# Moving the rope of half the index queries from VectorE to GpSimd, and three weight passes of VectorE to later places

## The chip, the cores and the metric

The kernel runs on one core of a Trainium2 chip. The metric is the device time in microseconds of one execution; the median over several executions is what is compared. The engines are TensorE (PE, with its weight loads as PEld), VectorE (DVE), ScalarE (ACT), GpSimd (POOL) and SyncE (SP), which here only issues DMAs. Each engine has its own queue of instructions and works through it strictly in order; semaphores order the engines against each other.

## The reference

256 rows of a 1024-wide state pass through two blocks. The first has a sparse attention layer with a SwiGLU feed-forward, and an HGRN2 layer (a gated linear recurrence in chunks of 64) with another SwiGLU; the second has a block attention layer and a feed-forward with a short convolution. Everything is float32. Two places matter here.

The index part of the sparse attention turns the index queries and keys by position ("rope") and sums over eight heads to score every key for every query; the 64 best keys are then kept:

```python
q_idx = (c_q @ w_iq).reshape(B, T, IDX_HEADS, IDX_DIM)
q_idx = apply_rope(q_idx, cos_i[:, :, None], sin_i[:, :, None])
rel = jax.nn.relu(jnp.einsum('bqhd,bsd->bhqs', qib, k_idx))
score = jnp.einsum('bqh,bhqs->bqs', wb, rel).astype(jnp.float32)
_, sel = lax.top_k(score, topk)
```

The recurrence, whose output is normed per head and gated before the projection:

```python
S = jnp.exp(b_last[..., 0, :])[..., None] * S + jnp.einsum('bhsk,bhsv->bhkv', kc * jnp.exp(b_last - b), vc)
o = rms_norm(o, g_norm) * jax.nn.silu(g.astype(jnp.float32).reshape(B, T, HGRN_HEADS, HGRN_V_DIM))
return o.reshape(B, T, D_MODEL).astype(dt) @ w_o
```

## The kernel before

The weights stream through the chip in units of 128 x 2048 floats. SyncE loads unit u into `raw` (a ring of five slots); ScalarE's `hi(u)` (L592) rounds it into `whi` (a ring of four); VectorE's `lo(u)` (L601), or GpSimd's `lo_unit(u)` (L485), subtracts and leaves the rest in `wlo`, in the slot of `raw`. TensorE then makes each product of three matmuls (`products`, L1798 to L1800: low state by high weight, high state by low weight, high by high), each 512 columns wide. The semaphores `w_hi`, `w_lo` and `w_used` count the units in order, so a unit's low part must be there before TensorE begins with that unit, and SyncE may refill a slot when it is used. The order of all work on each engine is written out by hand, one long program for each engine; `lo(u)` and `hi(u)` calls stand between the other work.

**The index stage.** Unit `U_IQ` = 3 holds the weights of the index queries, `U_UQ` = 4 those of the attention queries. TensorE computes the index queries in two halves of four heads, ScalarE and VectorE copy them from PSUM into `qi` (semaphores `qi_a`, `qi_b`), and a rope in place follows (function `rope`, L357 to L362: four multiplications into the scratch tiles `rt1` to `rt4`, a wait, a subtraction and an addition; all operands lie in SBUF). `qi_r` counts roped halves. VectorE does the index keys (rope, `ki_r`), three small copies (L1390 to L1395), `lo(4)`, the rope of the first half, the copy of one row tile of the second half (L1401) and the rope of the second half. Then it adds the scores of the eight heads, head by head and each in two pieces (L1417 for head 0, L1420 for the others, inputs and output in SBUF), and finds the largest. TensorE transposes `qi` in four events of two heads (L1766). Its queue reads: events 0 and 1 (wait for `qi_r` 1), scores of heads 0 and 1, event 2 (waits for `qi_r` 2), scores of heads 2 and 3, event 3, and so on; after the scores come the attention queries from `U_UQ` (L1798 to L1800 into PG). ScalarE's queue reads: transposes of events 0 and 1, relu of heads 0 and 1 (L807), transposes of event 2, relu of heads 2 and 3, event 3, the others, then `hi(6)` and the copies of the attention queries. GpSimd issues the DMA of the relative distances (L489), waits for the whole score (`iacc` 16), and then does the ropes of the attention keys and queries.

**The HGRN stage.** `U_H` is its first unit, `U_HO` = `U_H` + 16 the first of the output projection. The decay within a chunk is applied in seven levels. For each level i, TensorE multiplies keys by queries (`level(i)`, L2253, L2247), waiting for `lv_x` (the operands have been decayed, `decayed(i - 1)`, L1497 and L1498, VectorE) and for the result of the level before to have been taken out of PSUM: by VectorE up to level 3 (`take`, L1525), by ScalarE for levels 4 to 6 (L885, `lv_copied`). Between levels TensorE works on weight units `U_H + 10` to `U_H + 14`. VectorE's queue carries `lo(U_H + 15)`, `lo(U_H + 16)`, `lo(U_H + 17)` and the gate product `sg` (L1564) between its levels. After the levels come the outputs of the heads, their mean squares (L1583, `mean_squares`), GpSimd's power (L474), the product with the gate (`gated`, L1596), the transposes of events `ho` 0 to 3 (L1766), their high and low parts (ScalarE L641, VectorE `gained_lo`, L1094), and the projection: `down(U_HO)` needs `gained_lo(0)`, `closing` with `U_HO + 1`, `+ 2` and `+ 3` needs `gained_lo(1)`, `(2)` and `(3)`.

Of the kernel before, what the change touches and what calls it, by code (L numbers as in the profile page):

```python
# [140 lines left out]
def build(nc, w, out):  # L141
    ctx = ExitStack()
    with ctx:
# [5 lines left out]
        def S(name):  # L149
            if name not in sems:  # L150
                sems[name] = ctx.enter_context(nc.semaphore(name))
            return sems[name]
# [29 lines left out]
        def flat(ap):  # L182
            return ap.rearrange("p a b -> p (a b)")
# [246 lines left out]
        def _(pool):  # L430
# [60 lines left out]

            pool.wait_ge(S("trig"), 1)
            pool.wait_ge(S("k_in"), 2)
            pool.wait_ge(S("iacc"), 2 * HI)
# [573 lines left out]
        def _(vec):  # L1068
# [3 lines left out]
            def turned(e):  # L1072
                vec.wait_ge(S("t_full"), e + 1)

            def full(u):
                vec.wait_ge(S("w_used"), u + 1)
# [301 lines left out]
            for r in range(RT):  # L1378
# [8 lines left out]
                .then_inc(S("ki_r"), 1)  # L1387

            turned(e + 1)
            ve_.tensor_copy(lbt[:, :], TB[:, (e + 1) % 2, 176:192])  # L1390
# [4 lines left out]
            ve_.memset(relv[0:HQ, T:REL_W], -NEG).then_inc(S("relv"), 1)  # L1395
            lo(4)
            vec.wait_ge(S("ki_r"), 1)
            for f in range(2):
                if f:
                    full(U_IQ)  # L1400
                    ve_.tensor_copy(qi[:, 0, HALF:D], PA[:, 2, :]).then_inc(S("qi_b"), 1)  # L1401
                    vec.wait_ge(S("qi_b"), 1)
                    vec.wait_ge(S("qi_r"), 1)
                vec.wait_ge(S("qi_a"), f + 1)
                q_half = qi[:, :, f * HALF:(f + 1) * HALF].rearrange("p r (g c) -> p r g c", g=HI // 2)
                rope(ve_, link, q_half, HI // 2, ROTI, ROT).then_inc(S("qi_r"), 1)

# [147 lines left out]
            take(1)  # L1555
            lo(U_H + 15)
            decayed(2)
            take(2)
            lo(U_H + 16)
            decayed(3)  # L1560
            take(3)
            decayed(4)
            vec.wait_ge(S("g_sig"), 1)
            link(ve_.tensor_tensor(flat(sg), flat(sg), flat(fT), ALU.mult))  # L1564
            decayed(5)
# [9 lines left out]
            for b in range(2):  # L1575
                vec.wait_ge(S("lv_cross"), b + 1)
                ve_.tensor_copy(flat(aT[:, 2, 4 * b:4 * b + 4, :]), TB[:, b, :]).then_inc(S("aT2"), 1)
            lo(U_H + 17)

# [24 lines left out]
            gated(1, PA[:, 1, :])  # L1604
            gained_lo(0)
            lo(U_HO + 2)
            mean_squares(2)
# [814 lines left out]
```

## Time and profile before

| | before |
|---|---|
| median of 3 runs | 947.39 us (947.38 to 950.95) |
| the profiled execution: its own time | 947.61 us |
| the profiled execution: span, first to last instruction | 945.8 us |
| TensorE busy in it | 917.8 us, 97% |
| granted TensorE clock, mean | 0.997 |

The span is the stretch that the trace covers; the device time also holds 1.8 us around it. A share of 97% for TensorE is a sum over stages; where TensorE stands still is read from the timeline. In a row of the timeline the first number is the start in us from the start of the span, the second how long the row lasts, then engine, line, operation, output and inputs by the program's names, and in square brackets how long the engine was idle before it and who ended that. The tiles of the state (`qi`, `score`, `sg`, `aT` and most others) are all parts of one tensor `work`, so go by the lines.

### The profile page before, as it was taken

What the parts mean: (1) busy time and instruction counts of PE and PEld (TensorE: products, weight loads), DVE (VectorE), ACT (ScalarE), POOL (GpSimd) and SP (SyncE); (2) the same over time, 40 slices, a digit from 0 to 9 for tenths busy, and PEclk for the clock granted to TensorE, in tenths of its full rate; (3) what the DMA queues carried; (4) which work ended last, traced back from release to release, by engine and by line L of the source; (5) the groups of instructions that cost most, each with busy time, mean ns of one, the idle gap of its engine ahead of it and who ended that gap; (6) DMA issues with size and microseconds to landing.
All of it is one profiled execution on the core that took longest, in us unless ns stands there. A gap on an engine that the chain in (4) does not pass through costs nothing.

```text
span 945.8 us, 13781 instructions
## 1 busy us (share of the span) xinstructions
PE 917.8 (97%) x5667; PEld 758.4 (80%) x5667; DVE 587.2 (62%) x916; ACT 458.1 (48%) x609; POOL 155.5 (16%) x128
## 2 busy tenths in 40 slices
PE   7989999999999999899999999999999999999996
PEld 6767788888887997788888888878777788888885
DVE  5874774654648579878646455494323567777775
ACT  5766352434433443543434244345656465564653
POOL 4165300000005400013000000040455201010011
PEclk9999999999999999999999999999999999999998
DMA  9891475556546654246655555548432465555631
GB/s 315 180 169 48 167 225 185 178 183 199 196 150 211 219 156 159 92 134 203 220 179 198 199 179 178 178 163 303 137 132 92 154 217 183 178 178 178 183 128 45
DMA packets 104383, 164.91 MB, mean 174 GB/s; under 512 B 4028, under 2 KB 74731, under 8 KB 104321
## 3 DMA queue, kind: packets, MB, share of 16 engines
q1 hardware_dynamic: 101056, 152.61, 48.9%
q0 software_dynamic: 3264, 11.42, 5.7%
q8 instruction: 45, 0.74, 0.3%
q14 instruction: 18, 0.14, 0.1%
HBM read 159.83 MB, written 4.19 MB: 173 GB/s over the span
## 4 chain that ended last, share of the span: by engine, by line
PE 85%; DVE 8%; ACT 4%; issue 1%; DMA 1%; POOL 1%; DVEq 0%; POOLq 0%; ACTq 0%
PE PG L1798 12%; PE PA L1798 12%; PE PG L1800 12%; PE PG L1799 12%; PE PA L1800 11%; PE PA L1799 11%; DVE wlo L601 2%; ACT whi L592 1%; PE PG L1935 1%; PE TB L2385 1%; DVE work L1525 1%; PE TB L1789 1%; PE TB L2050 1%; PE PA L2202 1%; PE PA L2201 1%
## 5 line engine op out<-in xcount | busy, mean ns | idle before, releaser
L601 DVE TENSOR_TENSOR wlo<-raw,whi 128x2048 fp32r<-128x2048 f32 x124 | 289.9, 2355 | 62.9 <-ACT whi L592 62.9
L592 ACT ACTIVATE whi<-raw 128x2048 fp32r<-128x2048 f32 x142 | 269.3, 1913 | 46.1 <-PE PA L1800 18.5
L1798 PE MATMUL PG<-whi,xlo 128*128 128x512 f32 (+1 forms) x548 | 216.9, 396 | 0.1
L1800 PE MATMUL PG<-whi,xhi 128*128 128x512 f32 (+1 forms) x548 | 212.8, 388 | 0.0
L1799 PE MATMUL PG<-wlo,xhi 128*128 128x512 f32 (+1 forms) x548 | 212.5, 388 | 0.0
L1798 PE MATMUL PA<-whi,xlo 128*128 128x512 f32 (+1 forms) x292 | 117.3, 402 | 3.0 <-DVE xlo L1106 1.3
L1800 PEld LDWEIGHTS PG<-whi,xhi 128*128 128x128 f32 x548 | 102.9, 188 | 21.3
L1798 PEld LDWEIGHTS PG<-whi,xlo 128*128 128x128 f32 x548 | 103.0, 188 | 20.5 <-DVE xlo L1106 0.7
L1799 PEld LDWEIGHTS PG<-wlo,xhi 128*128 128x128 f32 x548 | 103.1, 188 | 19.4
L1800 PE MATMUL PA<-whi,xhi 128*128 128x512 f32 (+1 forms) x292 | 112.6, 386 | 0.0
L1799 PE MATMUL PA<-wlo,xhi 128*128 128x512 f32 (+1 forms) x292 | 112.3, 385 | 0.0
L474 POOL TENSOR_TENSOR rstd<-ve,mhalf 128x1 f32<-128x1 f32 (+1 forms) x19 | 16.3, 865 | 496.1 <-DVE ve L1202 376.4
L485 POOL TENSOR_TENSOR wlo<-raw,whi 128x2048 fp32r<-128x2048 f32 x18 | 83.1, 4617 | 86.9 <-ACT whi L592 47.4
L1798 PE MATMUL PA<-whi,flo 128*128 128x512 f32 x216 | 84.6, 392 | 0.2 <-DVE flo L1702 0.2
L1800 PE MATMUL PA<-whi,fhi 128*128 128x512 f32 x216 | 84.2, 390 | 0.0
L1799 PE MATMUL PA<-wlo,fhi 128*128 128x512 f32 x216 | 84.0, 389 | 0.0
L1278 DVE TENSOR_TENSOR work<-PG,work 128x512 f32<-128x512 f32 x18 | 12.5, 692 | 106.9 <-ACT work L717 106.9
L717 ACT ACTIVATE work<-PG 128x512 f32<-128x512 f32 x18 | 10.8, 600 | 137.3 <-PE PG L1800 137.3
L1798 PEld LDWEIGHTS PA<-whi,xlo 128*128 128x128 f32 x292 | 54.9, 188 | 17.2 <-DVE xlo L1106 2.2
L1800 PEld LDWEIGHTS PA<-whi,xhi 128*128 128x128 f32 x292 | 54.9, 188 | 11.3
L1799 PEld LDWEIGHTS PA<-wlo,xhi 128*128 128x128 f32 x292 | 55.0, 188 | 9.1
L1798 PEld LDWEIGHTS PA<-whi,flo 128*128 128x128 f32 x216 | 40.5, 188 | 9.3 <-DVE flo L1702 1.1
(289 smaller groups left out, 1166.4 us busy)
## 6 DMA issues: line engine op xcount, KB each, us to landing
raw<-in_ffn_w_gate SPq DMA_DIRECT2D x44, 512.0 KB, 4.0
raw<-in_ffn_w_up SPq DMA_DIRECT2D x44, 512.0 KB, 5.0
raw<-in_ffn_w_down SPq DMA_DIRECT2D x22, 1024.0 KB, 4.8
raw<-in_w_up SPq DMA_DIRECT2D x44, 512.0 KB, 4.6
raw<-in_hgrn_w_in SPq DMA_DIRECT2D x16, 1024.0 KB, 5.2
raw<-in_w_qkv SPq DMA_DIRECT2D x12, 1024.0 KB, 5.2
raw<-in_w_down SPq DMA_DIRECT2D x11, 1024.0 KB, 4.8
raw<-in_att_w_o SPq DMA_DIRECT2D x4, 1024.0 KB, 8.4
```

The costliest lines, as they stand in the source:

```text
L474: pool.tensor_tensor(rstd[:, a:a + m], ve[:, a:a + m], mhalf[:, a:a + m], ALU.pow)\
L485: pool.tensor_tensor(wlo[:, s, :], raw[:, s, :], whi[:, g, :].bitcast(F32), ALU.subtract)\
L592: nc.scalar.activation(whi[:, g, 0:n_], raw[:, s, 0:n_], ACT.Copy).then_inc(S("w_hi"), 1)
L601: nc.vector.tensor_tensor(wlo[:, s, 0:n_], raw[:, s, 0:n_], whi[:, g, 0:n_].bitcast(F32), ALU.subtract).then_inc(S("w_lo"), 1)
L717: ac.activation(fe, sums[:, 0:2, 0:FC], ACT.Sigmoid).then_inc(S("gate"), 1)
L1278: link(ve_.tensor_tensor(fh, sums[:, 0:2, 0:FC], fe, ALU.mult))
L1525: ins = ve_.copy_predicated(dst, mk, src)
L1789: last = nc.tensor.transpose(TB[:, e % 2, k * P:(k + 1) * P], rows[:, r, (4 * g + k) * P:(4 * g + k + 1) * P], ident[:, :])
L1798: mm(dst, xl[:, k, rows], whi[:, g, cols], start=first, stop=False)
L1799: mm(dst, xh[:, k, rows], wlo[:, s, cols], start=False, stop=False)
L1800: return mm(dst, xh[:, k, rows], whi[:, g, cols], start=False, stop=last_)
L1935: last = mm(PG[:, c, a:a + n_], qT[rows, p, r * P:(r + 1) * P], keys(p)[rows, 0:n_], start=True, stop=True)
```

## The change

GpSimd ropes the second half of the index queries, ahead of the ropes of the attention keys and queries. VectorE no longer does it; `lo(4)` is cut into four quarters, two ahead of the small copies and two behind the copy of the second half. In the HGRN stage `lo(U_H + 15)` moves from ahead of `decayed(2)` to behind `decayed(4)`; `lo(U_H + 16)` and `lo(U_H + 17)`, which are `lo(U_HO)` and `lo(U_HO + 1)`, move behind `gained_lo(0)`, and the product of the gate moves from between `decayed(4)` and `decayed(5)` to the place where `lo(U_H + 17)` was. TensorE, ScalarE and SyncE keep their programs.

```diff
--- before.py
+++ after.py
@@ -490,6 +490,12 @@
                 .then_inc(S("rel_out"), 16)
 
             pool.wait_ge(S("trig"), 1)
+            pool.wait_ge(S("qi_r"), 1)
+            pool.wait_ge(S("qi_a"), 2)
+            pool.wait_ge(S("qi_b"), 1)
+            rope(pool, link, qi[:, :, HALF:D].rearrange("p r (g c) -> p r g c", g=HI // 2), HI // 2, ROTI, ROT)\
+                .then_inc(S("qi_r"), 1)
+            pool.wait_ge(S("qi_r"), 2)
             pool.wait_ge(S("k_in"), 2)
             pool.wait_ge(S("iacc"), 2 * HI)
             link(rope(pool, link, pin[:, :, C_K:C_K + P].rearrange("p r (g c) -> p r g c", g=2), 2, ROT, 0))
@@ -1386,6 +1392,8 @@
             rope(ve_, link, pin[:, :, C_KI:C_WI].rearrange("p r (g c) -> p r g c", g=1), 1, ROTI, ROT)\
                 .then_inc(S("ki_r"), 1)
 
+            for q in range(2):
+                lo_quarter(4, q)
             turned(e + 1)
             ve_.tensor_copy(lbt[:, :], TB[:, (e + 1) % 2, 176:192])
             ve_.tensor_copy(cw[:, :, :], TB[:, (e + 1) % 2, 0:176].rearrange("p (j c) -> p j c", j=4))\
@@ -1393,17 +1401,14 @@
             vec.wait_ge(S("reldist"), 1)
             ve_.tensor_scalar(relv[0:HQ, 0:T], PG[0:HQ, 0, 0:T], -1.0, None, ALU.mult).then_inc(S("relv"), 1)
             ve_.memset(relv[0:HQ, T:REL_W], -NEG).then_inc(S("relv"), 1)
-            lo(4)
             vec.wait_ge(S("ki_r"), 1)
-            for f in range(2):
-                if f:
-                    full(U_IQ)
-                    ve_.tensor_copy(qi[:, 0, HALF:D], PA[:, 2, :]).then_inc(S("qi_b"), 1)
-                    vec.wait_ge(S("qi_b"), 1)
-                    vec.wait_ge(S("qi_r"), 1)
-                vec.wait_ge(S("qi_a"), f + 1)
-                q_half = qi[:, :, f * HALF:(f + 1) * HALF].rearrange("p r (g c) -> p r g c", g=HI // 2)
-                rope(ve_, link, q_half, HI // 2, ROTI, ROT).then_inc(S("qi_r"), 1)
+            vec.wait_ge(S("qi_a"), 1)
+            rope(ve_, link, qi[:, :, 0:HALF].rearrange("p r (g c) -> p r g c", g=HI // 2), HI // 2, ROTI, ROT)\
+                .then_inc(S("qi_r"), 1)
+            full(U_IQ)
+            ve_.tensor_copy(qi[:, 0, HALF:D], PA[:, 2, :]).then_inc(S("qi_b"), 1)
+            for q in range(2, 4):
+                lo_quarter(4, q)
 
             vec.wait_ge(S("future"), 1)
             for hd in range(HI):
@@ -1553,15 +1558,12 @@
             lo(U_H + 14)
             decayed(1)
             take(1)
-            lo(U_H + 15)
             decayed(2)
             take(2)
-            lo(U_H + 16)
             decayed(3)
             take(3)
             decayed(4)
-            vec.wait_ge(S("g_sig"), 1)
-            link(ve_.tensor_tensor(flat(sg), flat(sg), flat(fT), ALU.mult))
+            lo(U_H + 15)
             decayed(5)
 
             for part in range(2):
@@ -1575,7 +1577,8 @@
             for b in range(2):
                 vec.wait_ge(S("lv_cross"), b + 1)
                 ve_.tensor_copy(flat(aT[:, 2, 4 * b:4 * b + 4, :]), TB[:, b, :]).then_inc(S("aT2"), 1)
-            lo(U_H + 17)
+            vec.wait_ge(S("g_sig"), 1)
+            link(ve_.tensor_tensor(flat(sg), flat(sg), flat(fT), ALU.mult))
 
             def mean_squares(b):
 
@@ -1603,6 +1606,8 @@
             gated(0, PA[:, 0, :])
             gated(1, PA[:, 1, :])
             gained_lo(0)
+            lo(U_HO)
+            lo(U_HO + 1)
             lo(U_HO + 2)
             mean_squares(2)
             mean_squares(3)
```

VectorE in the index stage before, from the end of the first half's rope to the first piece of the score (L362 ends the rope, L1401 copies a row tile of the second half, L357 to L362 are its rope, L1417 is head 0):

```order
L362 TENSOR_TENSOR work<-work 128x2x4x16
L1401 COPY work<-PA 128x512
L357 TENSOR_TENSOR work<-work 128x2x64
L358 TENSOR_TENSOR work<-work 128x2x64
L359 TENSOR_TENSOR work<-work 128x2x64
L360 TENSOR_TENSOR work<-work 128x2x64
L361 TENSOR_TENSOR work<-work 128x2x4x16
L362 TENSOR_TENSOR work<-work 128x2x4x16
L1417 SCALAR_TENSOR_TENSOR work<-work 128x128
L1417 SCALAR_TENSOR_TENSOR work<-work 128x256
```

The same place of the change (L624 is a quarter of `lo(4)`, L1409 the copy, L1422 and L1425 the scores of head 0 and 1):

```order
L362 TENSOR_TENSOR work<-work 128x2x4x16
L1409 COPY work<-PA 128x512
L624 TENSOR_TENSOR wlo<-raw,whi 128x512 x2
L1422 SCALAR_TENSOR_TENSOR work<-work 128x128
L1422 SCALAR_TENSOR_TENSOR work<-work 128x256
L1425 SCALAR_TENSOR_TENSOR work<-work 128x128
L1425 SCALAR_TENSOR_TENSOR work<-work 128x256
```

The six instructions of the rope have left VectorE's queue, and two quarters of the weight pass stand in their place, directly ahead of the scores.

GpSimd before, from the DMA of the relative distances on (L489; the rows behind it are the rope of the attention keys):

```order
L489 DMA rel_scratch<-work 2048x1x384
L357 TENSOR_TENSOR work<-work 128x2x16
L358 TENSOR_TENSOR work<-work 128x2x16
L359 TENSOR_TENSOR work<-work 128x2x16
L360 TENSOR_TENSOR work<-work 128x2x16
L361 TENSOR_TENSOR work<-work 128x2x2x8
L362 TENSOR_TENSOR work<-work 128x2x2x8
L498 COPY work<-work 128x2x64 x4
```

and in the change:

```order
L489 DMA rel_scratch<-work 2048x1x384
L357 TENSOR_TENSOR work<-work 128x2x64
L358 TENSOR_TENSOR work<-work 128x2x64
L359 TENSOR_TENSOR work<-work 128x2x64
L360 TENSOR_TENSOR work<-work 128x2x64
L361 TENSOR_TENSOR work<-work 128x2x4x16
L362 TENSOR_TENSOR work<-work 128x2x4x16
L357 TENSOR_TENSOR work<-work 128x2x16
```

The rope of half the index queries (rows of 2x64 and 2x4x16) now stands ahead of that of the keys.

VectorE at the output projection before, from the gate product of the first heads (L1596) to the low part of event `ho` 1 (the second row of L1094):

```order
L1596 SCALAR_TENSOR_TENSOR work<-PA,rstd,work 128x128 x8
L1094 SCALAR_TENSOR_TENSOR xlo<-TB,work,xhi 128x512
L601 TENSOR_TENSOR wlo<-raw,whi 128x2048
L1583 TENSOR_REDUCE work<-work 128x4
L1586 TENSOR_SCALAR ve<-work 128x4
L1583 TENSOR_REDUCE work<-work 128x4
L1586 TENSOR_SCALAR ve<-work 128x4
L1094 SCALAR_TENSOR_TENSOR xlo<-TB,work,xhi 128x512
```

and in the change (the same lines are L1599 and L1100, the weight pass is L607):

```order
L1599 SCALAR_TENSOR_TENSOR work<-PA,rstd,work 128x128 x8
L1100 SCALAR_TENSOR_TENSOR xlo<-TB,work,xhi 128x512
L607 TENSOR_TENSOR wlo<-raw,whi 128x2048 x3
L1586 TENSOR_REDUCE work<-work 128x4
L1589 TENSOR_SCALAR ve<-work 128x4
L1586 TENSOR_REDUCE work<-work 128x4
L1589 TENSOR_SCALAR ve<-work 128x4
L1100 SCALAR_TENSOR_TENSOR xlo<-TB,work,xhi 128x512
```

Between the low parts of events 0 and 1 there are now three weight passes where there was one.

## Rows read from the trace of the kernel before

**Rows 1.** The page of the profile: its head and the busy time of each engine
```profile
span 945.8 us, 13781 instructions
...
PE 917.8 (97%) x5667; PEld 758.4 (80%) x5667; DVE 587.2 (62%) x916; ACT 458.1 (48%) x609; POOL 155.5 (16%) x128
```

**Rows 2.** The timeline of VectorE, the index stage (start us, us, engine, line)
```profile
31.12 0.17 DVE L1390 COPY lbt<-TB 128x16 f32<-128x16 f32 x1 [1.02 <-PE TB L2110]
...
32.14 2.22 DVE L601 TENSOR_TENSOR wlo<-raw,whi 128x2048 fp32r<-128x2048 f32 x1
...
35.60 0.68 DVE L1401 COPY work<-PA 128x512 f32<-128x512 f32 x1
...
38.70 0.75 DVE L1417 SCALAR_TENSOR_TENSOR work<-work 128x128 f32<-128x128 f32 x2 [0.95 <-ACT work L807]
```

**Rows 3.** The timeline of TensorE, the index stage
```profile
35.74 1.09 PE L1766 MATMUL TB<-ident,work 128*128 128x128 f32 x8 [1.00 <-DVE work L362]
...
38.56 0.60 PE L1766 MATMUL TB<-ident,work 128*128 128x128 f32 x4
```

**Rows 4.** The timeline of ScalarE, the index stage
```profile
43.82 0.49 ACT L807 ACTIVATE work<-PA 128x384 f32<-128x384 f32 x1 [0.36 <-DVE work L1420]
```

**Rows 5.** The timeline of GpSimd: the first and last instruction of a rope
```profile
48.63 0.46 POOL L357 TENSOR_TENSOR work<-work 128x128 f32<-128x128 f32 x1 [0.52 <-ACT work L819]
...
50.84 0.46 POOL L362 TENSOR_TENSOR work<-work 128x128 f32<-128x128 f32 x1
```

**Rows 6.** The timeline of all engines where GpSimd and VectorE run at once
```profile
102.61 1.41 DVE L1207 SCALAR_TENSOR_TENSOR h<-h,mv,gvec 128x512 f32<-128x512 f32 x2
...
102.77 1.01 POOL L474 TENSOR_TENSOR rstd<-ve,mhalf 128x1 f32<-128x1 f32 x1 [2.50 <-DVE ve L1202]
...
764.63 2.29 DVE L601 TENSOR_TENSOR wlo<-raw,whi 128x2048 fp32r<-128x2048 f32 x1
...
765.97 2.09 POOL L563 TENSOR_TENSOR work<-work 128x512 f32<-128x512 f32 x1 [16.24 <-ACT work L1024]
...
780.94 1.30 POOL L563 TENSOR_TENSOR work<-work 128x512 f32<-128x512 f32 x1 [12.88 <-ACT work L1024]
...
781.06 3.33 DVE L601 TENSOR_TENSOR wlo<-raw,whi 128x2048 fp32r<-128x2048 f32 x1
```

**Rows 7.** The timeline of VectorE, the levels of the decay
```profile
375.58 2.33 DVE L601 TENSOR_TENSOR wlo<-raw,whi 128x2048 fp32r<-128x2048 f32 x1
...
386.42 1.69 DVE L1525 COPY_PREDICATED work<-maskt,PA 128x128 f32<-128x128 uint8 x8
...
390.48 2.29 DVE L1564 TENSOR_TENSOR work<-work 128x2048 f32<-128x2048 f32 x1
```

**Rows 8.** The timeline of TensorE, the levels of the decay
```profile
362.70 1.41 PE L2253 MATMUL PA<-work 128*32 128x16 f32 x128
...
380.86 1.64 PE L2253 MATMUL PA<-work 128*32 128x16 f32 x128 [0.15 <-DVE work L1525]
...
387.05 1.65 PE L2253 MATMUL PA<-work 128*32 128x16 f32 x128 [1.61 <-DVE work L1525]
...
392.13 1.15 PE L2253 MATMUL PA<-work 128*32 128x32 f32 x61 [1.66 <-issue]
```

**Rows 9.** The timeline of ScalarE, the levels of the decay
```profile
385.48 1.02 ACT L895 ACTIVATE work<-TB 128x1024 f32<-128x1024 f32 x1 [5.50 <-PE TB L1800]
...
388.36 3.64 ACT L885 ACTIVATE work<-PA 16x64 f32<-16x64 f32 x16
```

**Rows 10.** The timeline of VectorE, around the output projection
```profile
411.66 2.28 DVE L601 TENSOR_TENSOR wlo<-raw,whi 128x2048 fp32r<-128x2048 f32 x1
...
421.83 1.41 DVE L1094 SCALAR_TENSOR_TENSOR xlo<-TB,work,xhi 128x512 fp32r<-128x512 f32 x2 [1.37 <-ACT xhi L641]
```

**Rows 11.** The timeline of TensorE, around the output projection
```profile
413.22 0.60 PE L1766 MATMUL TB<-ident,work 128*128 128x128 f32 x4
...
420.48 1.03 PE L1766 MATMUL TB<-ident,work 128*128 128x128 f32 x8
```

## The prediction

> **What bounds the kernel now.** I read the page first. TensorE is busy for 917.8 of 945.8 us [rows 1], so a change on other engines can win at most what TensorE stands still for, here and in the two stages that are touched. Then the timelines of the index stage and of the HGRN stage, engine by engine, looking on TensorE's rows for the brackets that say who ended an idle time. In the index stage TensorE is ready at 34.74 and waits 1.00 us for VectorE's rope of the first half (L362) before it can transpose the queries [rows 3]. VectorE stood idle for 1.02 us shortly before, then did the weight pass `lo(4)` in 2.22 us, and only then that rope [rows 2]. Until the end of the scores the stage is a chain over all engines: VectorE starts head 0 at 38.70 [rows 2], TensorE's next transposes are at 38.56 [rows 3], and ScalarE's last relu waits 0.36 us for VectorE [rows 4]; what is late here makes the attention queries late, which stand behind it in ScalarE's queue, and with them GpSimd's ropes and TensorE. In the HGRN stage TensorE waits 0.15 us for VectorE ahead of level 3 and 1.61 us ahead of level 4, and stands for 1.66 us in level 5 with nothing shown that it waited for [rows 8]. VectorE is packed there: a weight pass at 375.58, another like it later, then `take(3)` at 386.42, and the gate product at 390.48 [rows 7]. At the output projection TensorE has no wait at all: 30 products between 413.57 (0.35 behind the start of the transposes) and 420.48, which is 0.230 us for one [rows 11].
>
> **The index stage, if GpSimd ran undisturbed.** The first two quarters of `lo(4)`, about 0.6 us each, fill the 1.02 us in which VectorE was idle. The three copies and the first rope then start about 1.9 us sooner and the rope is done by 33.8. TensorE transposes at 34.74, 1.00 us sooner, and heads 0 and 1 reach VectorE at 37.70 and 38.55. VectorE copies its tile of the second half from 34.8 to 35.45 (0.68, [rows 2]). GpSimd wakes at about 35.6. Its rope of 128x128 operands lasts from 48.63 to 51.30 in the trace, 2.67 us [rows 5] (two such rows, one for each half of the attention queries), so it is done at 38.27, and TensorE, some 0.14 us behind it, transposes event 2 at 38.4. Before, it did so at 38.56 [rows 3]. That is the point of the stage: in TensorE's queue event 2 stands ahead of the scores of heads 2 and 3, so what heads 0 and 1 won is given back at head 2. Undisturbed, the gain is 0.15 us, not 1.
>
> **The index stage, as I expect it.** GpSimd isn't undisturbed. Twice in the trace it runs beside a VectorE instruction with both inputs in SBUF [rows 6]. At 780.94 GpSimd starts first, for 1.30 us, and VectorE's weight pass, begun 0.12 us later, takes 3.33 us instead of 2.29: longer by 1.04, nearly the rest of GpSimd's instruction. At 764.63 the weight pass was first, and GpSimd's product took 2.09 instead of 1.30, until the pass had ended. The small power of GpSimd at 102.77 takes 1.01 beside VectorE's L1207, which has two SBUF inputs as well. So each shuts the other out for a whole instruction. The ropes of GpSimd before lay beside VectorE's search for the largest, which has one input, and show nothing of it. In the change the rope (35.6 to 38.3) lies beside the last two quarters of `lo(4)` and both pieces of heads 0 and 1, all with two SBUF inputs. Taking turns, with 0.42 us for an instruction of the rope, 0.6 for a quarter and 0.75 for the two pieces of a head [rows 2, 5]: quarter to 36.0, rope 1 to 36.4, quarter to 37.0, rope 2 and 3 to 37.8, piece to 38.1, rope 4 to 38.5, piece to 38.9, rope 5 to 39.3, piece to 39.6, rope 6 to 40.0. TensorE transposes event 2 at 40.15 instead of 38.56: **1.6 us slower**. From head 2 on VectorE goes at its own pace as before, so nothing is caught up. Bounds: a gain of 0.15 when nothing collides; a loss of 2.4 when the rope waits for both quarters and both heads in full (2.67 + 1.2 + 1.5 from 35.6 is 40.97).
>
> By the Trainium skill ("SBUF — State Buffer", section "Who interferes with whom"), "A DVE instruction with two SBUF inputs contends with a GpSimd instruction that reads SBUF", and whoever is first keeps the other out for the whole instruction. By that rule the index stage ends later than before, and without it 0.15 us sooner; the trace agrees with it in the rows just named, 3.33 against 2.29 and 2.09 against 1.30.
>
> **The levels of the decay.** Two weight passes and the gate product, 2.2 to 2.3 us each, leave the queue between the levels. Level 3 then starts when TensorE is ready, 0.2 us sooner, and isn't paced by the copies (1.64 us before, 1.41 for level 0, [rows 8]): 0.44 won. `take(3)` comes some 2.9 us sooner, so level 4 has no wait: another 1.6 us for TensorE. But it can't keep it, because ScalarE comes next. Its `take(4)` lasts 3.64 us from 388.36 to 392.00, packed behind the copy of the gate at 385.48 and its sigmoid, and that copy waits for TensorE's last products ahead of level 4 [rows 9], which win only the 0.44. So `take(4)` ends at 391.56, the last bank of level 5 ends about 0.34 later, at 391.9, where it was 392.13 + 1.07 = 393.20 [rows 8]. **1.3 us faster** at the end of level 5. The moved pass `lo(U_H + 15)` lies in VectorE's wait for level 5 and costs nothing (if that cover were gone, up to 2.2). Levels 6 and the outputs follow at the same distance; the gate product takes the place of a pass of the same length ahead of the mean squares. Bounds: 0.44, if ScalarE can't use more than that; 3.4 (0.15 + 1.61 + 1.66), if all waits went.
>
> **The output projection.** Two passes of 2.2 us now stand between `gained_lo(0)` and `gained_lo(1)`. VectorE's work from 411.66 to 421.83 holds 1.37 us of idle time [rows 10], so 8.80 us of work; with 4.40 more and the 0.70 of `gained_lo(2)` itself it reaches the end of `gained_lo(2)` at 425.6. On the clock of before TensorE wants that at 420.48 + 0.79 (transposes) + 6 x 0.230 = 422.65 [rows 11]. So TensorE comes **2.9 us later** than its own pace would allow, spread over waits for `lo(U_HO)` (0.3), `gained_lo(1)` (1.1), `gated(3)` (0.3) and `gained_lo(2)` (1.1). All of this moves with the 1.3 us won, so the difference stays: 2.9 - 1.3 = **1.6 us slower** for the HGRN stage. Bounds of the 2.9: 2.2 if one pass finds cover, 4.4 if neither does. The DMA of later units hangs on `w_used`, which moves by these amounts; units are there some us ahead, so I put it at nothing.
>
> **Sum.** 1.6 + 2.9 - 1.3 = 3.2 us on the profiled execution's 947.61, which is 0.2 above the median of 947.39. Against the median I say **950.6 us**. A difference of under 0.5% (4.7 us) is about what a measurement of this kernel can't tell from no change.
>
> **The rivals.**
> - Forecast, both terms as above: 950.6, by its own bounds 949.2 to 952.1. Chance 0.48.
> - The ropes don't collide, or hardly (GpSimd gets its turns in VectorE's gaps): -0.15 + 1.6, 948.9. For it speaks that the pieces of a head are short and leave gaps; against it [rows 6]. Chance 0.13.
> - The other side, faster: VectorE's chain at the projection has cover that I don't see, so that only the gain of the levels shows. It decides from the point where `gained_lo(1)` and `(2)` together make TensorE wait less than 1.3 us. With an undisturbed rope too, 947.4 - 0.15 - 1.3 = 945.9; with the collision 947.7. Against it: VectorE has 1.37 us of idle time in that stretch and gets 4.4 us of work. Chance 0.14, mostly for the second.
> - The levels give nothing but the 0.44, since the 1.66 us in level 5 isn't a wait for another engine and may return elsewhere: 947.4 + 1.6 + 2.9 - 0.4 = 951.5. Chance 0.12.
> - Both stages at their dear ends: 2.4 + 4.4 - 1.3 = 5.5, 952.9. Chance 0.09.
> - TensorE's clock falls in the longer wait (2.5 us from 37.65 to 40.15). The mean granted clock was 0.997, and no row shows a fall after a wait of 1.66 us [rows 8]. If the 5 us of matmuls behind it ran at half the clock it would be 955 or more. Chance 0.04.
>
> **The numbers.** The range 947.4 to 952.5 leaves out part of the faster rival, the dear ends and the clock. Slower by over 0.5% (above 952.1) takes the last two in the main: 0.10. Faster by over 0.5% would need 4.7 us, more than all waits named here: 0.01. The rest, 0.89, is no change that can be told.
>
> **What would show it.** Right: TensorE transposes events 0 and 1 at 34.7, and event 2 at about 40.1, released by GpSimd's rope, whose instructions take up to 1 us instead of 0.46; VectorE's pieces of heads 0 and 1 are longer than those of head 4. No wait ahead of level 4; ScalarE's `take(4)` in a row until 391.6 + 1.6; new waits of TensorE for L1100 of about 1 us each. Wrong: rope instructions of 0.46 throughout, no waits of TensorE for L1100, or a wait ahead of level 5 that ends with VectorE instead of ScalarE.

## The result and the profile after

The changed kernel took 951.06 us (median of 12 executions, 949.78 to 953.53) against 947.99 us of the kernel before, timed with it (12 executions, 947.25 to 950.95): ratio 1.0027, 95% interval 1.0016 to 1.0039. It is 3.1 us slower. The prediction said 950.6 us and a range of 947.4 to 952.5. The profiled execution took 953.0 us; its span is 5.4 us longer than in [rows 1].

The page of the changed kernel: its head and the busy times.

```profile
span 951.2 us, 13785 instructions
...
PE 921.7 (97%) x5667; PEld 760.7 (80%) x5667; DVE 586.9 (62%) x913; ACT 458.1 (48%) x609; POOL 159.0 (17%) x134
```

The six instructions of a rope left VectorE and came to GpSimd, whose busy time grew by 3.5 us. TensorE has as many matmuls as before and is busy for 3.9 us more: that can't be a wait, and is the first sign that the clock had a part in it.

For the sums below I also need three rows of the kernel before that stand in no group yet: on VectorE the last instruction of the index keys' rope, on TensorE the cross products behind level 6 and the first transposes behind the output projection.

```profile
29.91 0.19 DVE L362 TENSOR_TENSOR work<-work 128x32 f32<-128x32 f32 x1
...
398.28 0.38 PE L2277 MATMUL TB<-work 128*128 128x128 f32 x2
...
435.02 0.38 PE L1789 MATMUL TB<-ident,h 128*128 128x128 f32 x2
```

**The index stage after.** The timelines of GpSimd, VectorE and TensorE of the changed kernel, in this order.

```profile
36.09 0.73 POOL L357 TENSOR_TENSOR work<-work 128x128 f32<-128x128 f32 x1 [2.11 <-DVE work L1409]
36.80 0.89 POOL L358 TENSOR_TENSOR work<-work 128x128 f32<-128x128 f32 x1
37.65 0.45 POOL L359 TENSOR_TENSOR work<-work 128x128 f32<-128x128 f32 x1
38.06 0.57 POOL L360 TENSOR_TENSOR work<-work 128x128 f32<-128x128 f32 x1
38.72 0.52 POOL L361 TENSOR_TENSOR work<-work 128x128 f32<-128x128 f32 x1
39.19 0.50 POOL L362 TENSOR_TENSOR work<-work 128x128 f32<-128x128 f32 x1
```
```profile
30.32 0.18 DVE L362 TENSOR_TENSOR work<-work 128x32 f32<-128x32 f32 x1
30.42 1.29 DVE L624 TENSOR_TENSOR wlo<-raw,whi 128x512 fp32r<-128x512 f32 x2
...
35.23 0.69 DVE L1409 COPY work<-PA 128x512 f32<-128x512 f32 x1 [1.32 <-PE PA L1805]
35.83 1.55 DVE L624 TENSOR_TENSOR wlo<-raw,whi 128x512 fp32r<-128x512 f32 x2
37.98 0.94 DVE L1422 SCALAR_TENSOR_TENSOR work<-work 128x128 f32<-128x128 f32 x2 [0.59 <-ACT work L813]
39.02 0.95 DVE L1425 SCALAR_TENSOR_TENSOR work<-work 128x128 f32<-128x128 f32 x2
```
```profile
35.02 1.04 PE L1771 MATMUL TB<-ident,work 128*128 128x128 f32 x8
...
39.75 0.66 PE L1771 MATMUL TB<-ident,work 128*128 128x128 f32 x4 [1.75 <-POOL work L362]
```

The index keys' rope ends 0.41 us later than before (30.32 against 29.91), before any edit could act, so 0.41 is taken off everything here. TensorE transposes events 0 and 1 without a wait, where it waited 1.00 us in [rows 3]; then it waits 1.75 us for GpSimd and transposes event 2 at 39.75, against 38.56 in [rows 3]: 0.78 later after the 0.41. The rope lasts from 36.09 to 39.69, 3.60 us, against 2.67 for the one of [rows 5]. Two instructions of it are long, the two beside VectorE's quarters (0.73 and 0.89, not 0.46), and the quarters beside them took 1.55 us for two, not 1.29. Beside the pieces of heads 0 and 1 the rope hardly suffers (0.45 to 0.57), while the pieces do: 0.94 and 0.95 for two, where [rows 2] has 0.75.

**The levels after.** TensorE and ScalarE, the timeline.

```profile
386.16 1.35 PE L2258 MATMUL PA<-work 128*32 128x16 f32 x128
...
390.16 0.50 PE L2258 MATMUL PA<-work 128*32 128x32 f32 x16 [1.06 <-ACT work L891]
391.08 0.45 PE L2258 MATMUL PA<-work 128*32 128x32 f32 x16 [0.41 <-ACT work L891]
392.00 0.64 PE L2258 MATMUL PA<-work 128*32 128x32 f32 x16 [0.47 <-ACT work L891]
392.91 0.64 PE L2258 MATMUL PA<-work 128*32 128x32 f32 x16 [0.27 <-DVE work L1503]
393.48 0.80 PE L1803 MATMUL PG<-whi,xlo 128*128 128x512 f32 x1
394.08 0.63 PE L1804 MATMUL PG<-wlo,xhi 128*128 128x512 f32 x1
...
400.78 1.95 PE L2282 MATMUL TB<-work 128*128 128x128 f32 x16
```
```profile
389.14 5.90 ACT L891 ACTIVATE work<-PA 16x64 f32<-16x64 f32 x24
```

And the same place by windows: time in the window, busy time of PE, PEld, DVE, ACT and POOL with instructions, then the granted clock.

```profile
390.00:392.00 2.00, 0.95 (x33) 0.82 (x34) 2.00 (x2) 1.86 (x10) 0.00 (x0) 0.91 0.29 117
392.00:394.00 2.00, 1.73 (x33) 1.54 (x34) 1.29 (x3) 1.87 (x9) 0.00 (x0) 0.50 0.03 8
394.00:396.00 2.00, 2.00 (x6) 1.32 (x4) 0.88 (x2) 1.00 (x4) 0.00 (x0) 0.50 0.00 0
396.00:398.00 2.00, 2.00 (x17) 1.66 (x16) 0.00 (x0) 0.38 (x1) 0.00 (x0) 0.50 0.00 0
398.00:400.00 2.00, 2.00 (x22) 1.85 (x22) 1.36 (x4) 1.36 (x4) 0.00 (x0) 0.89 0.00 0
```

The wait ahead of level 4 is gone (1.61 in [rows 8]). In its place are four waits within level 5, 2.2 us together: ScalarE now paces TensorE bank by bank. The trace puts the fourth to VectorE's L1503, but that instruction belongs to `decayed(5)`, for which level 5 does not wait. The four banks start 0.91 to 0.92 us apart (390.16, 391.08, 392.00, 392.91), and a bank's share of ScalarE's 3.64 us for `take(4)` is 0.91, so the fourth is ScalarE's too. The stand of 1.66 us with nothing shown ([rows 8], "issue") is gone. Then the granted clock is 0.50 from 392 to 398, its lower level of 1.2 GHz, and a product takes 0.63 instead of 0.39. It fell at about 391.6, in the third of the four waits (in a window from 391.50 to 391.75 it is 0.74, in the next 0.50).

**The output projection after.** TensorE and VectorE, the timeline.

```profile
416.61 0.47 PE L1803 MATMUL PA<-whi,xlo 128*128 128x512 f32 x1 [0.27 <-DVE wlo L607]
...
423.18 0.50 PE L1803 MATMUL PA<-whi,xlo 128*128 128x512 f32 x1 [0.85 <-DVE xlo L1100]
...
428.11 0.50 PE L1803 MATMUL PA<-whi,xlo 128*128 128x512 f32 x1 [0.74 <-DVE xlo L1100]
...
440.51 1.03 PE L1794 MATMUL TB<-ident,h 128*128 128x128 f32 x8
```
```profile
413.52 0.75 DVE L1100 SCALAR_TENSOR_TENSOR xlo<-TB,work,xhi 128x512 fp32r<-128x512 f32 x1 [2.91 <-ACT xhi L647]
414.19 6.69 DVE L607 TENSOR_TENSOR wlo<-raw,whi 128x2048 fp32r<-128x2048 f32 x3
...
422.38 0.75 DVE L1100 SCALAR_TENSOR_TENSOR xlo<-TB,work,xhi 128x512 fp32r<-128x512 f32 x1
```

Three passes in a row, 6.69 us, lie between `gained_lo(0)` (413.52) and `gained_lo(1)` (422.38), and TensorE waits for the second. Just ahead of `gained_lo(0)` VectorE was idle for 2.91 us.

**The marks of the HGRN stage.** Each profiled execution starts this stage at another time, so I count from the start of level 0 on TensorE (362.70 before, [rows 8]; 363.93 after). The marks are the product behind level 5, the first cross product, and the first transposes behind the projection. The last column tells for how long TensorE had the lower clock from 388 to 400: twice what the mean granted clock of each window lacks to 1.00, times the window (after: 2 x (0.09 x 2 + 0.50 x 6 + 0.11 x 2) = 6.8 us). The runs are told below.

| kernel | level 5 over | cross products | projection over | at the lower clock |
|---|---|---|---|---|
| before | 30.50 | 35.58 | 72.32 | 0 |
| after | 29.55 | 36.85 | 76.58 | 6.8 us |
| HGRN part alone (run 2) | 29.53 | 35.74 | 75.46 | 3.4 us |
| passes placed (run 4) | 29.33 | 34.43 | 71.20 | 0 |
| after, level 5 filled (run 5) | 29.30 | 34.41 | 74.12 | 0 |
| after, again (run 9) | 29.32 | 34.42 | 74.12 | 0 |
| early quarters, HGRN stage as before (run 6) | 31.20 | 37.17 | 73.92 | 6.8 us |
| all placed, filled (run 7) | 29.32 | 34.39 | 71.14 | 0 |
| all placed, not filled (run 8) | 29.52 | 37.16 | 73.92 | 6.8 us |

The 5.4 us of the profiled execution are then 0.41 that lay ahead of the change, 0.8 in the index stage (level 0 starts 1.23 later, less the 0.41), and 4.26 in the HGRN stage. Where the clock held (runs 5 and 9) the HGRN stage costs 74.12 - 72.32 = 1.80 us: 1.18 won up to the end of level 5 (30.50 - 29.32, run 9), 2.98 lost from there to the end of the projection. The other 2.46 us of this execution are the clock.

### The profile page after: what moved, and what is told of

Read it like the earlier page. It is cut to its first block, busy times and chain, and to the rows that moved or that the text cites. A ratio compares the mean times of both kernels' runs of the same rounds, so it can differ in the third digit from the quotient of the medians.

```text
span 951.2 us, 13785 instructions
## 1 busy us (share of the span) xinstructions
PE 921.7 (97%) x5667; PEld 760.7 (80%) x5667; DVE 586.9 (62%) x913; ACT 458.1 (48%) x609; POOL 159.0 (17%) x134
## 4 chain that ended last, share of the span: by engine, by line
PE 84%; DVE 8%; ACT 4%; issue 1%; POOL 1%; DMA 1%; DVEq 0%; POOLq 0%; ACTq 0%
PE PG L1803 12%; PE PG L1805 12%; PE PG L1804 12%; PE PA L1803 12%; PE PA L1805 11%; PE PA L1804 11%; DVE wlo L607 2%; ACT whi L598 1%; PE PG L1940 1%; PE TB L2390 1%; PE TB L1794 1%; PE TB L2055 1%; PE PA L2207 1%; PE PA L2206 1%; PE PA L2205 1%
## 5 line engine op out<-in xcount | busy, mean ns | idle before, releaser
L607 DVE TENSOR_TENSOR wlo<-raw,whi 128x2048 fp32r<-128x2048 f32 x123 | 287.5, 2356 | 61.8 <-ACT whi L598 61.8
```

The source lines that it names most:

```text
L607: nc.vector.tensor_tensor(wlo[:, s, 0:n_], raw[:, s, 0:n_], whi[:, g, 0:n_].bitcast(F32), ALU.subtract).then_inc(S("w_lo"), 1)
```

## The experiments

**1. The index part alone,** and **2. the HGRN part alone,** each put into the kernel before as in the change.

```diff
             pool.wait_ge(S("trig"), 1)
+            pool.wait_ge(S("qi_r"), 1)
+            pool.wait_ge(S("qi_a"), 2)
+            pool.wait_ge(S("qi_b"), 1)
+            rope(pool, link, qi[:, :, HALF:D].rearrange("p r (g c) -> p r g c", g=HI // 2), HI // 2, ROTI, ROT)\
...
+            for q in range(2, 4):
+                lo_quarter(4, q)
```
```diff
-            lo(U_H + 15)
             decayed(2)
...
             decayed(4)
...
+            lo(U_H + 15)
             decayed(5)
...
             gained_lo(0)
+            lo(U_HO)
+            lo(U_HO + 1)
             lo(U_HO + 2)
```

> The kernel before with the index part of the change alone: the rope of the second half on GpSimd and the weight pass lo(4) in four quarters. Theory 1 (the rope is kept waiting by two quarters and four pieces of the scores; event 2 of the transposes comes 0.8 us later): the time is 0.8 us above before (0.3 to 1.3). Theory 2 (the 0.8 us between the traces is the noise of the first loads, and the index stage is even): within 0.3 of before. Theory 3 (the ropes win what heads 0 and 1 win): 0.5 to 1.0 below. In the trace each of the six rope instructions that lies beside a quarter or a piece should take 0.5 to 0.9 us, the others 0.46.

> The kernel before with the moves of the HGRN stage alone. Theory 1 (1.0 to 1.3 us won at level 5, 2.9 lost at the output projection): 1.6 to 2.0 us above before where the clock of TensorE holds, and some 2 us more in executions where it falls at level 5. Theory 2 (the falling clock is all that is lost; without it the two parts cancel): not above before by more than 0.5 in executions with a mean clock of 0.997 or more. Theory 3 (the index part is the loss): equal to before.

The index part: 948.67 us, ratio 1.0005 (0.9994 to 1.0016), which the time alone can't tell from none. Its trace can. TensorE and GpSimd, the timeline:

```profile
39.04 0.66 PE L1771 MATMUL TB<-ident,work 128*128 128x128 f32 x4 [1.74 <-POOL work L362]
```
```profile
35.39 0.73 POOL L357 TENSOR_TENSOR work<-work 128x128 f32<-128x128 f32 x1 [2.08 <-DVE work L1409]
...
38.49 0.49 POOL L362 TENSOR_TENSOR work<-work 128x128 f32<-128x128 f32 x1
```

Its key rope began its last instruction at 29.67, 0.24 before that of the kernel before, so event 2 is 39.04 - 38.56 + 0.24 = 0.72 late; the rope lasts 3.59. The long rope comes again and costs about 0.75, as theory 1 has it.

The HGRN part: 951.37 us, ratio 1.0027 (1.0018 to 1.0036), by its median all of the change's loss. Ten of its 12 executions have a mean clock of 0.996 or less (950.52 to 952.06); the two above it took 949.51 and 949.68, 1.3 to 1.4 above the kernel before, where theory 1 had said 1.6 to 2.0. The two parts add up to more than the whole (0.4 + 3.1 against 3.1), but the intervals are 2 us wide, and how often the clock falls differs between them.

**3. Both ropes stay on VectorE,** and only the quarters of `lo(4)` are placed: two in the idle stretch ahead of the small copies, two in the one ahead of the copy of the second half.

```diff
+            for q in range(2):
+                lo_quarter(4, q)
             turned(e + 1)
...
-            lo(4)
...
                 if f:
+                    for q in range(2, 4):
+                        lo_quarter(4, q)
                     full(U_IQ)
```

> The kernel before with lo(4) in quarters, two ahead of the small copies and two ahead of the copy of the second half, where VectorE was idle for 1.3 us, and both ropes on VectorE. Theory 1: the first transposes come 1.0 us sooner, the second rope runs from 36 to 37.4 and holds nothing up, so all behind it comes sooner: 0.8 to 1.0 us below before. Theory 2 (the index stage is bound by something else, as the DMA or the chain from the keys): equal to before.

947.27 us against 948.26 of the kernel before, ratio 0.9990 (0.9981 to 1.0000). TensorE and VectorE, the timeline:

```profile
37.58 0.60 PE L1769 MATMUL TB<-ident,work 128*128 128x128 f32 x4
```
```profile
30.06 0.18 DVE L362 TENSOR_TENSOR work<-work 128x32 f32<-128x32 f32 x1
```

Event 2 starts 38.56 - 37.58 + 0.15 = 1.13 us sooner, with no wait: theory 1. So what the stage had to give was in the place of the weight pass, and moving the rope to GpSimd was not needed for it.

**4. The passes of the HGRN stage, placed.** `lo(U_H + 15)` and the gate product as in the change, but `lo(U_HO)` into VectorE's wait for level 6 and `lo(U_HO + 1)` into the 2.91 us of idle time ahead of `gained_lo(0)`.

```diff
             decayed(4)
...
+            lo(U_H + 15)
             decayed(5)
+            lo(U_HO)
...
             gated(1, PA[:, 1, :])
+            lo(U_HO + 1)
             gained_lo(0)
```

> The kernel before with lo(U_H + 15) behind decayed(4), lo(U_H + 16) behind decayed(5), lo(U_H + 17) ahead of gained_lo(0), and the gate product behind the copies of aT: the same moves out of the levels, but each pass in a stretch where VectorE is idle. Theory 1: the 1.0 to 1.3 us at level 5 stay won and the waits for gained_lo(1), gated(3) and gained_lo(2) are gone: 1.0 to 1.3 us below before where the clock holds, equal to before or up to 1 above where it falls. Theory 2 (the levels win nothing, since ScalarE bounds them in both kernels): equal to before with the clock held.

948.28 us, ratio 0.9994 (0.9986 to 1.0003). In its trace TensorE has no wait at the projection any more, and the stage is 1.12 us shorter than before (71.20 against 72.32). The time doesn't show it, and the single executions say why: four at a clock of 0.997 took 945.96 to 946.84, eight at 0.996 or less 948.21 to 949.29. The groups are the ones of theory 1, the first somewhat lower than it said (1.4 to 2.3 us below the kernel before, not 1.0 to 1.3). That made the clock a suspect of its own, beside the two places of the change.

**5. The holes in level 5, filled.** The changed kernel with seven extra products on TensorE (the trace has 5674 matmuls for 5667; the text below says eight of 256 columns, the rows show seven of 512): four where it waits for ScalarE's first bank, one ahead of each other bank.

```diff
                 for b in range(4):
+                    if i == 5:
+                        warm(1 if b else 4)
...
+            def warm(n_):
...
+                pe.wait_ge(S("g_raw"), 2)
+                for _ in range(n_):
+                    mm(TB[:, 0, :], xhi[:, 4, 0:P], flat(xhi[:, 4:6, :]), start=True, stop=True)
```

> The changed kernel, with eight extra 128x256 products of TensorE into a PSUM bank that nothing reads at that point, put in level 5: four ahead of its first bank, one ahead of each other bank (the output stays the reference's). Theory 1, the clock: in the profiled execution of the changed kernel TensorE waited 1.06, 0.42, 0.47 and 0.27 us for ScalarE between 389.10 and 392.91, its granted clock fell to 0.50 right after, and 6 products with 2.86 instead of 1.58 us and level 6 with 3.0 instead of 2.0 us cost 2.2 us; the executions of the changed kernel at a mean clock of 0.996 or less take 951.8 to 953.5, those above it 949.8 to 951.2. If the holes are what lets the clock fall, the products in them hold it at 1.00 through 390 to 400, no execution lies below 0.997, and the median falls from 951.06 to about 950.1, with no execution above 951.5. Theory 2: the clock falls by chance or by power, not by these holes: the same mixture of 0.995 to 0.998 as before, median about 951. Theory 3: the products are in the way of the scores' own by more than the clock gives: 4 x about 0.11 us at the first bank, up to +0.5 us.

950.56 us (9 executions), ratio 1.0025 (1.0012 to 1.0039). In the timeline of TensorE the first of the four waits is filled like this:

```profile
390.72 1.09 PE L2268 MATMUL TB<-xhi 128*128 128x512 f32 x4
391.92 0.45 PE L2260 MATMUL PA<-work 128*32 128x32 f32 x16
```

The granted clock is 1.00 in all windows from 388 to 402. But the profiled execution has a mean of 0.996 all the same, and the windows show that it fell elsewhere, ahead of the attention scores, behind two waits of 0.84 and 0.83 us that the profiled execution of the kernel before has too, with the clock held:

```profile
54.00:56.00 2.00, 1.25 (x8) 0.78 (x8) 2.00 (x13) 0.61 (x2) 1.34 (x4) 0.75 1.00 177
56.00:58.00 2.00, 2.00 (x6) 1.38 (x5) 1.93 (x9) 0.00 (x0) 0.89 (x1) 0.50 0.98 181
```

By the median alone this settled nothing, since run 5 and the changed kernel were timed on different occasions; runs 9 and 10 below were timed together.

**6. The rope without the quarters.** The index part again, with quarters 2 and 3 ahead of the copy, so that GpSimd's rope can meet only the heads' pieces.

```diff
+            for q in range(2, 4):
+                lo_quarter(4, q)
             full(U_IQ)
             ve_.tensor_copy(qi[:, 0, HALF:D], PA[:, 2, :]).then_inc(S("qi_b"), 1)
-            for q in range(2, 4):
-                lo_quarter(4, q)
```

> The kernel before, with the index part of the change (GpSimd ropes the second half of the queries), but with the quarters 2 and 3 of lo(4) ahead of the copy of the third bank instead of beside GpSimd's rope. So the rope of GpSimd can meet only the pieces of the heads' scores. Theory 1, the shared port: in the changed kernel the rope's first two instructions lay beside two small quarters and still took 0.73 and 0.89 instead of 0.44 to 0.46 us, the whole rope 3.6 instead of 2.67; the copy of the bank comes about 0.4 us later than in the index part alone, the rope meets the head pieces for its whole length (about 3.3 to 3.8 us), and TensorE's transpose of event 2 starts 0 to 0.5 us after that of the index part alone: whole 948.3 to 949.3. Theory 2: only the work of lo(4) collides: the rope takes 2.7 to 3.0 us and the transpose starts about 0.4 us before that of the index part alone: whole 947.7 to 948.3.

GpSimd, VectorE and TensorE, the timeline:

```profile
36.39 0.45 POOL L357 TENSOR_TENSOR work<-work 128x128 f32<-128x128 f32 x1 [2.09 <-DVE work L1411]
...
38.57 0.50 POOL L362 TENSOR_TENSOR work<-work 128x128 f32<-128x128 f32 x1
```
```profile
30.66 0.18 DVE L362 TENSOR_TENSOR work<-work 128x32 f32<-128x32 f32 x1
...
38.28 1.07 DVE L1422 SCALAR_TENSOR_TENSOR work<-work 128x128 f32<-128x128 f32 x2 [2.06 <-ACT work L813]
```
```profile
39.12 0.66 PE L1771 MATMUL TB<-ident,work 128*128 128x128 f32 x4 [0.82 <-POOL work L362]
```

The rope takes 2.68 us. This execution is 0.75 late at the key rope, so event 2 stands at 39.12 - 0.75 = 38.37, 0.19 sooner than before: theory 2, though by more than it had said (0.91 ahead of the 0.72 of run 1, not 0.4). The prediction had given 0.15 for an undisturbed rope. Theory 1 also erred in saying the copy would come later; the quarters fit into VectorE's idle time ahead of it. The time, 948.39 us, ratio 1.0006 (0.9994 to 1.0019), holds four executions at a clock of 0.994 (949.66 to 951.10) and tells nothing.

In its profile too the clock was down in levels 5 and 6, though its HGRN stage is that of the kernel before. The timeline of TensorE, a window, and the timeline of ScalarE:

```profile
387.68 1.64 PE L2258 MATMUL PA<-work 128*32 128x16 f32 x128 [1.59 <-DVE work L1530]
...
392.77 1.82 PE L2258 MATMUL PA<-work 128*32 128x32 f32 x61 [0.65 <-issue]
```
```profile
388.00:392.00 4.00, 4.00 (x125) 2.99 (x126) 4.00 (x9) 3.81 (x15) 0.00 (x0) 0.70 0.59 241
```
```profile
389.00 3.64 ACT L891 ACTIVATE work<-PA 16x64 f32<-16x64 f32 x16
```

Two things can be read here. The clock fell at about 389.6, some 2 us behind the wait of 1.59 us ahead of level 4 and before the stand of level 5: so it can fall in this stage without the four short waits. And the stand, 0.65 us here, ends at 392.77, 0.13 behind the end of ScalarE's `take(4)` (389.00 + 3.64 = 392.64). It does so in the kernel before as well (392.13 against 388.36 + 3.64 = 392.00, [rows 8, 9]) and in runs 1 and 3 (392.64 against 392.51, 391.14 against 391.02). What the trace calls "issue" therefore ends with ScalarE's last copy, as the last bank of the changed kernel does.

**7 and 8. Runs 3 and 4 together,** with the fill of run 5 and without it.

> The kernel before with what the earlier runs gained: both ropes on VectorE with the quarters of lo(4) placed around them (about -1.0 us), the levels' and the output projection's low halves placed so that no product waits for them (about -1.4 us up to the output projection), and the eight extra products in level 5 that are to hold the clock (-1 to -2 us where it falls otherwise, at most +0.4 where it would have held). Theory 1: the three add, since they lie at 38, 390 and 415 to 435 us: 945.0 to 946.2, ratio 0.997 to 0.998, with no execution at a clock below 0.996. Theory 2: the clock falls in any case: about 946.8 to 947.3.

> As the run before, without the eight extra products in level 5. In the run of the placed low halves alone, executions at a mean clock of 0.997 took 945.96 to 946.84 and those at 0.996 or less 948.2 to 949.3. Theory 1, the holes in level 5 let the clock fall in some executions: two groups again, at about 944.9 to 945.8 and 947.1 to 948.3, median 1 us or so above that with the products. Theory 2, the extra products change nothing: the same median as with them, within 0.3 us.

With the fill 945.64 us, ratio 0.9977 (0.9967 to 0.9987); without it 946.18 us, ratio 0.9981 (0.9973 to 0.9990). Both beat the kernel before, by 2.2 and 1.8 us by their ratios. Two of 12 executions are at 0.996 or less with the fill, six of 12 without; the two intervals overlap. For run 7 theory 1 holds. For run 8 its two groups are there, but the second is not as late as it said: 946.34 to 946.98 with one at 948.07, against 947.1 to 948.3, so the medians differ by 0.5 and not by 1 us. The window from 392 to 396 of the two, first with the fill, then without:

```profile
392.00:396.00 4.00, 4.00 (x42) 3.32 (x41) 4.00 (x6) 3.17 (x8) 0.00 (x0) 1.00 0.00 0
```
```profile
392.00:396.00 4.00, 4.00 (x24) 3.06 (x23) 2.84 (x3) 1.15 (x4) 0.00 (x0) 0.50 0.00 0
```

**9 and 10. The changed kernel with and without the fill, on one chip.** The code is that of the change and of run 5.

> The changed kernel itself, once more, as the partner on the same chip of the run with the eight extra products in level 5; whether those products change the time was left open, since the two were timed on different occasions (median 951.06, five of 12 executions at a mean clock of 0.996 or less, against 950.56, two of nine). Theory 1, the holes in level 5 let the clock fall in a part of the executions: again about four in ten at 0.996 or less and at 951.8 to 953.5, the median 0.5 to 1.0 us above that of the partner. Theory 2, the extra products change nothing: the two medians agree within 0.3 us.

> The changed kernel with the eight extra products of TensorE in level 5, on the same chip as the run before. Theory 1: in its profile the granted clock is 1.00 from 388 to 402, at most two of twelve executions at 0.996 or less, median 950.0 to 950.6. Theory 2: the clock falls in this stretch in spite of the products, or as many executions lie at 0.996 or less as without them, median about 951.

| | median | at 0.997 or more | at 0.996 or less |
|---|---|---|---|
| changed kernel | 951.12 us | 6 of 12, 949.44 to 950.24 | 6 of 12, 952.00 to 952.83 |
| with the fill | 950.15 us | 11 of 12, 949.49 to 950.60 | 1 of 12, 952.27 |

With the first occasion, 11 of 24 executions of the changed kernel lie at the lower clock, and 3 of 21 with the fill, one of which (the profiled execution of run 5) had its fall ahead of the attention scores. So uneven a split comes by chance 3 times in 100 (Fisher's exact test; 7 in 100 for the pair on one chip alone), so that the fill helps is likely, not certain. In both profiles of this pair the clock held, and there they agree: the projection is over at 437.19 and 437.17, so the seven products cost nothing. Theory 1 is borne out: without the products the clock falls in about half of the executions, which costs some 2.5 us where it happens (952.4 against 949.8, the middles of the two groups) and 1.0 us on the median here.

The kernel before has such executions too, fewer of them: 12 of the 90 timed beside these runs have a mean clock of 0.994 and took 949.65 to 951.62. (The marks of 0.994 and 0.996 aren't the same: a mean clock also holds the last 5 to 7.5 us, in which every profile here shows 0.50, and how long TensorE was down before. They are set where the times of each kernel part into two groups.)

## Why the prediction was right, and where its steps were off

- **Index stage, undisturbed rope: -0.15.** Measured -0.19 (run 6).
- **Index stage with the collision: +1.6.** The mechanism is right, its size was not: 0.78 in the changed kernel, 0.72 alone. The step that failed is "so each shuts the other out for a whole instruction", applied to operations of 0.4 us. The rows that it was read from already showed less: at 764.63 GpSimd lost 0.79 us where the pass had 0.95 left, at 780.94 VectorE lost 1.04 where GpSimd's product had 1.18 left. Up to the rope the working holds (copy foreseen at 34.8, measured 35.23 - 0.41 = 34.82; rope foreseen at 35.6, measured 35.68). Beside the quarters GpSimd lost 0.27 + 0.43 us. But from 37.65 to 39.97 four rope instructions and four pieces ran, which take 1.78 and 1.50 us by themselves ([rows 5, 2]: 0.445 and 0.375 each): 3.28 us of work in 2.32. They overlapped. GpSimd lost 0.26 in them, VectorE 0.39. By the Trainium skill ("SBUF — State Buffer", section "Who interferes with whom") what two such instructions share is "an exclusive lock"; taken so, one keeps the other out for its whole length. That they interfere is shown by runs 1 and 6, 3.59 against 2.68 us, with the quarters as the only difference; that nothing overlaps is not so in these rows.
- **Levels: -1.3.** Measured -1.18 with the clock held (run 9). ScalarE is the next limit, as said: `take(4)` begins at 389.14, and with the 3.64 us of [rows 9] ends at 392.78, less the 1.23 at which level 0 stands late is 391.55, where 391.56 was forecast. The 1.66 us of [rows 8] that the trace put to no engine did not return; a rival at 0.12 had them return elsewhere. As run 6 shows, their end is ScalarE's in the kernel before too.
- **Projection: +2.9.** Measured +2.98. The four waits were put at 0.3, 1.1, 0.3 and 1.1; the trace names 0.27 (`lo(U_HO)`), 0.85 and 0.74 (`gained_lo`). Product by product, run 9 against the kernel before, TensorE falls behind by 0.5, 1.1, 0.3 and 1.0 us at these four places; so the named waits are only a part of what each costs. Runs 4 and 7 show that the loss comes from the place alone: with the same passes elsewhere there is no wait.
- **Clock: left out of the sum.** A rival had it fall in the index stage, for +5 us, at a chance of 0.04. It fell at another place, in the levels, and more often than before the change (11 of 24 executions against 12 of 90; 3 of 21 with the fill), through the very step that was counted as a gain there: one wait of 1.61 us became four short ones with 16 small products between each. Foreseen was that ScalarE would pace level 5; that TensorE, idle for 2.2 of the 3.8 us from 389.10 to 392.91, could lose its clock by it was not. That the clock can fall in this stage in its old order too is shown by run 6. This made up for the collision being half as dear: 0.75 + 1.8 + about 0.5 to 1 for the clock on the median is 3.1 to 3.6, and 3.07 was measured. So the total of 3.2 was right partly by two errors against each other.

What stays open: why the clock falls in one execution and holds in the next with the same holes (the changed kernel again, 363.07 to 397.49, is as fast as with the fill). Where it falls in the 12 such executions of the kernel before was not profiled; run 6, with the same HGRN stage, gives one place; of the 11 of the changed kernel one was profiled. Open too is why, in the kernel before, TensorE does only 3 of level 5's 64 matmuls before the "issue" stand, though ScalarE, at 0.91 us for a bank from 388.36 on ([rows 9]), had copied two of the four banks by then.

## What to carry to other kernels

Look for idle time on the engine that is too full before giving its work to another one: both ropes stayed on VectorE and the stage still became 1.1 us shorter, once the weight pass was cut and put into the stretches in which it waited. A wait that is removed from TensorE is only worth what the engine behind it allows, and a passage in which TensorE gets its work in small pieces with waits between should be checked in the granted clock, window by window, in more than one execution. When a sum comes out right, check its terms apart: here two were off in opposite directions.

## What the runs showed of the hardware that was not expected

- GpSimd's multiplications of 128x128 took 0.73 and 0.89 us beside VectorE's two-input passes of 0.65 us, but 0.45 to 0.57 beside its two-input operations of 0.38; there VectorE's took 0.47 to 0.54 instead.
- Behind waits of 1.06 and 0.41 us and within a third of 0.47, with 0.45 to 0.50 us of small matmuls between them, the granted clock fell to 0.50 and stayed there for 6.8 us; in run 9, the same kernel with waits of 1.07, 0.34, 0.47 and 0.47, it was 1.00 throughout. In run 6 it fell while TensorE was at dense products, 2 us behind a wait of 1.59. With seven products in the holes 3 of 21 executions had a mean clock of 0.996 or less, without them 11 of 24.
- A stand of TensorE that the trace puts to no engine, 1.66 us in the kernel before, 1.66 and 1.67 in runs 1 and 3 and 0.65 in run 6, ended each time 0.12 to 0.13 us behind ScalarE's last copy ahead of it. The "issue" of a trace need not mean that nothing was waited for.
